# A fused two-layer inference kernel: where the squares of the second scan's RMS norm are summed

## The diff under test

Pool now adds the squares of the 16 tiles elementwise into a running sum of 128 x 384, which lies in two mask strips that are no longer read (the strips become one tensor for this). The first eight tiles are added between Pool's input tiles in the loop, the other eight after it, ahead of the last 20 of the 24 modulation column loads. PE makes one set of three products from the sum, at the eighth part of the output projection. ACT may overwrite a buffer of squares when Pool has added the tile two before. The cached part is brought into PSUM by transposes in place of products with the identity.

```diff
-SQ_LAG = 14
+SQ_AT = 7
...
-        strip_f = sb("strip_f", 3 * P)
-        strip_b = sb("strip_b", 3 * P)
+        strips = sb("strips", 6 * P)
+        strip_f, strip_b = strips[:, 0:3 * P], strips[:, 3 * P:6 * P]
+        sq_sum = (strips[:, 0:P], strips[:, 2 * P:4 * P])
...
-            def squares(c):
-                pe.wait_ge(sem("gsq_ready"), c + 1)
-                for t in range(NT):
-                    last = mm(msq_ps[:, t:t + 1], tile_of(b_sq[:, c % 2, :], t), mean_col[:, :], start=c == 0 and t == 0,
-                              stop=c == KE - 1, skip_group_check=True)
-                finish(last, msq_key if c == KE - 1 else None)
-                group["squared", c] = n_filled[0]
+            def squares():
+                pe.wait_ge(sem("sq_added"), KE)
+                key, ps = claim(pe, "single", bank=6)
+                for t, src in enumerate((sq_sum[0], sq_sum[1][:, 0:P], sq_sum[1][:, P:2 * P])):
+                    last = mm(ps[:, t:t + 1], src, mean_col[:, :], start=True, stop=True)
+                finish(last, key)
...
                         mm(y_ps[:, P * t:P * t + P], b_inter[:, g % 2, t - 1, P * (c % 4):P * (c % 4) + P], ident[:, :],
-                           start=t == 1, stop=False, skip_group_check=True)
+                           start=t == 1, stop=False, is_transpose=True, skip_group_check=True)
...
-                if m >= SQ_LAG and (m - SQ_LAG) % 2 == 0:
-                    squares((m - SQ_LAG) // 2)
...
             project_back("yB", "out", grid_rows, lambda k: pe.wait_ge(sem("gB_ready"), k + 1),
-                         norm_steps(2, 5, squares_left))
+                         norm_steps(2, 5, lambda stage, i: squares() if (stage, i) == (0, SQ_AT) else None))
...
+            def squared(c):
+
+                pool.wait_ge(sem("gsq_ready"), c + 1)
+                if c:
+                    pool.wait_ge(sem("sq_added"), c)
+                for out, src in zip(sq_sum, (b_sq[:, c % 2, 0:TP], b_sq[:, c % 2, TP:T])):
+                    if c:
+                        ins = pl.tensor_tensor(out=out, in0=out, in1=src, op=ALU.add)
+                    else:
+                        ins = pl.tensor_copy(out, src)
+                ins.then_inc(sem("sq_added"), 1)
+
             for c in range(13):
                 xdt(c)
+                if c >= 8:
+                    squared(c - 8)
             for g in range(G):
...
                 if g + 13 < KE:
                     xdt(g + 13)
+                    squared(g + 5)
...
-            columns(4)
+            columns(4, 0, 4)
+            for c in range(8, KE):
+                squared(c)
+            columns(4, 4)
             moe(1)
...
             def normed(c):
                 act.wait_ge(sem("g_ready"), c + 1)
                 if c >= 2:
-                    act.wait_ge(filled, group["squared", c - 2])
+                    act.wait_ge(sem("sq_added"), c - 1)
```

More of the change, by code:

```diff
@@ L1231, in z_part @@
                     used(n_slab_z)
-            def squares(c):
-                pe.wait_ge(sem("gsq_ready"), c + 1)
-                for t in range(NT):
-                    last = mm(msq_ps[:, t:t + 1], tile_of(b_sq[:, c % 2, :], t), mean_col[:, :], start=c == 0 and t == 0,
-                              stop=c == KE - 1, skip_group_check=True)
-                finish(last, msq_key if c == KE - 1 else None)
-                group["squared", c] = n_filled[0]
-            msq_key, msq_ps = claim(pe, "single", bank=6)
+            def squares():
[4 more added lines that the diff above has]
+                finish(last, key)
             for n in range(4):
```

## The program it belongs to

```python
# chunk scan, per direction: y = within-chunk part + cached part
y = jnp.einsum('bsrgh,brghp->bsghp', w, xc)
y = y + jnp.einsum('bsgn,bghpn->bsghp', Cc, hst) * jnp.exp(acs)[..., None]
...
y = yf + _flip(yb) + d_skip.reshape(G_B, HG_B)[..., None] * x
y = _rms_norm(y.reshape(bsz, l, E_B) * jax.nn.silu(z), norm_w)   # rsqrt(mean(y*y) + EPS), mean over 2048 channels
out = y.astype(h.dtype) @ w_out
```

## Baseline

| what | value |
|---|---|
| median of 3 runs | 1299.94 us (1296.19 to 1303.88) |
| profiled execution, its span | 1298.6 us |
| PE busy | 1200.2 us, 92% |
| DVE busy | 719.2 us, 55% |
| ACT busy | 381.5 us, 29% |
| Pool busy | 216.9 us, 17% |
| DMA, mean over the span | 221 GB/s |

### Profiler output for the unedited kernel

The page is one execution under the profiler, slowest core; times in us unless marked ns, Lnnn a source line. Parts: engine busy times, 40 slices in busy tenths (PEclk is TensorE's granted clock), DMA queues, the critical chain, the costliest instruction groups (busy, mean ns, idle before and its releaser), DMA issues.

```text
span 1298.6 us, 14659 instructions
## 1 busy us (share of the span) xinstructions
PE 1200.2 (92%) x5122; PEld 636.7 (49%) x5122; DVE 719.2 (55%) x1573; ACT 381.5 (29%) x828; POOL 216.9 (17%) x311
## 2 busy tenths in 40 slices
PE   6999989999999999899878899989999998899974
PEld 3555554664556444543324465656666543533321
DVE  0497676332472398731127894467886687551114
ACT  1434332222400101311115443445546310411111
POOL 5122400000010010002324200012334110010401
PEclk9999998889999999999988899999999999999996
DMA  9664112228495295499956532234434699199973
GB/s 379 251 210 162 66 33 98 97 89 250 174 393 195 84 373 206 167 418 425 425 217 244 206 119 81 98 110 151 150 119 154 230 365 401 49 398 425 425 273 145
DMA packets 76596, 287.54 MB, mean 221 GB/s; under 512 B 7676, under 2 KB 19196, under 8 KB 62700
## 3 DMA queue, kind: packets, MB, share of 16 engines
q1 hardware_dynamic: 42128, 185.35, 37.1%
q0 software_dynamic: 16928, 63.59, 13.3%
q10 hardware_dynamic: 17468, 37.67, 8.1%
HBM read 258.16 MB, written 28.43 MB: 221 GB/s over the span
## 4 chain that ended last, share of the span: by engine, by line
PE 62%; DVE 13%; DMA 11%; issue 8%; ACT 4%; SPq 1%; POOL 0%; ACTq 0%; DVEq 0%; POOLq 0%
PE bank L635 20%; PE bank L824 6%; DMA ring<-in_moe_gu 5%; PE bank L655 4%; PE bank L1040 4%; DVE arena L2041 3%; PE bank L1227 3%; PE bank L844 3%; PE bank L1076 2%; DVE arena L2654 2%; DMA arena<-in_ada_wT 2%; PE bank L928 2%; PE bank L970 2%; DMA ring<-in_b_w_out 2%; PE bank L1068 1%
## 5 line engine op out<-in xcount | busy, mean ns | idle before, releaser
L635 PE MATMUL bank<-hT,ring 128*128 128x384 f32 x896 | 299.0, 495 | 9.1 <-ACT arena L1649 4.8
L635 PEld LDWEIGHTS bank<-hT,ring 128*128 128x128 f32 x896 | 172.0, 194 | 128.3 <-issue 9.1
L655 PE MATMUL bank<-ring,arena 128*128 128x512 f32 (+1 forms) x512 | 172.3, 601 | 5.4 <-DMA ring<-in_b_w_out 3.3
L2041 DVE SCALAR_TENSOR_TENSOR arena<-arena 128x1024 f32<-128x1024 f32 x94 | 126.7, 1348 | 18.5 <-DMA arena<-in_ada_wT 11.4
L2082 DVE SCALAR_TENSOR_TENSOR arena<-arena,par 128x388 f32<-128x388 f32 x160 | 99.5, 624 | 59.6 <-ACT arena L1649 54.7
L655 PEld LDWEIGHTS bank<-ring,arena 128*128 128x128 f32 (+1 forms) x512 | 71.6, 193 | 96.2 <-issue 84.4
L824 PE MATMUL bank<-arena,hT 128*64 128x512 f32 (+2 forms) x384 | 101.2, 605 | 0.9 <-issue 0.9
L1227 PE MATMUL bank<-hT,ring 128*128 128x384 f32 x256 | 97.5, 507 | 0.8 <-ACT arena L1649 0.8
L1476 POOL DMA_DIRECT2D arena<-in_ada_wT x74 | 39.4, 535 | 243.0 <-DVE arena L2041 234.1
L1576 POOL TENSOR_TENSOR arena<-arena 128x192 f32<-128x192 f32 x64 | 42.8, 699 | 209.2 <-PE bank L1260 154.4
L2726 DVE TENSOR_TENSOR arena<-arena 128x1024 f32<-128x1024 f32 x32 | 41.6, 1301 | 35.3 <-ACT arena L1931 35.3
(11 more groups left out here) (430 smaller groups left out, 1674.1 us busy)
## 6 DMA issues: line engine op xcount, KB each, us to landing
arena<-in_moe_gu SPq DMA_DIRECT2D x50, 1024.0 KB, 15.7
arena<-in_ada_wT POOLq DMA_DIRECT2D x74, 512.0 KB, 6.1
arena<-in_moe_dn SPq DMA_DIRECT2D x28, 1024.0 KB, 16.1
ring<-in_b_w_in SPq DMA_DIRECT2D x40, 512.0 KB, 3.5
ring<-in_a_w_in SPq DMA_DIRECT2D x32, 512.0 KB, 6.9
ring<-in_moe_gu SPq DMA_DIRECT2D x14, 1024.0 KB, 18.7
arena<-acs_rows ACTq DMA_DIRECT2D x32, 384.0 KB, 3.6
yg<-arena ACTq DMA_DIRECT2D x18, 512.0 KB, 8.1
```

The source lines that it names most:

```text
L635: last = mm(keys[j][1][:, 0:T], w[:, k, P * j:P * j + P], hT[:, 4 * half + k, :], start=half == 0 and k == 0, stop=half == 1 and k == 3, s ...
L655: last = mm(keys[t][1][p:p + tokens.shape[1], :], tokens, w[:, j, :], start=k == 0, stop=k == KE - 1, skip_group_check=True)
L2041: ins = ve.scalar_tensor_tensor(out=products, in0=column_slot(i), scalar=1.0, in1=rows[:, v, :], op0=ALU.mult, op1=ALU.mult, accum_out=mod ...
```

## Timing with the edit

Slower: a run takes 0.67% more time than it did.

The changed kernel took 1310.53 us (median of 5 runs, 1309.04 to 1312.41) against 1300.17 us for the kernel before in the same comparison. The ratio is 1.0067, 95% interval 1.0047 to 1.0087: slower by about 9 us. The profiled execution of the changed kernel spans 1307.4 us, that of the kernel before 1298.6.

The account below looks back on a forecast made before the run. From step 14 the loop was taken as paced by VectorE's clamping and ScalarE's exponentials, TensorE rarely setting the pace; 1300 - 4 + 2 + 1 - 0.6 = about 1298 us, range 1289 to 1305.

Parts of the forecast that it names:

- 1 us lost: After the loop: VectorE may start its fifth column 1 us later, its load standing behind Pool's last additions.
- 0.6 us saved: Behind the diagonals: two sets of square products saved, 1.2 us, and one added; entered as 0.6 us off.
- 4 us saved in the loop: Loop: 3 us saved where TensorE is in the chain (first ten steps, four of the last), 1 us between.
- 2 given back to Pool: Loop: 2 us lost if half of Pool's 10 us of additions meets a VectorE clamp on the chain.
- The price of Pool's work: Loop: VectorE's clamps lose about 0.4 us for each microsecond of Pool's work beside them.
- half on the chain: Loop: half of Pool's 10 us of additions was supposed to meet a VectorE clamp on the chain.
- one more TensorE item of 0.6 us: Behind the diagonals: the one added set of square products, about 0.62 us of TensorE, against two sets saved.
- Pool's order: After the loop: the fifth column's load stands behind Pool's last additions, so that column may start 1 us later.
- The saving that VectorE swallows: First five projection parts: TensorE's 3 us saving is lost waiting for VectorE's diagonals, whose column sums don't get shorter.
- The strongest way to the slower side: Pool's additions delay VectorE's clamps throughout and late column loads starve it: 1307 us; slower by over 0.5% had 0.14.
- The fast rival: Loop: TensorE's occupancy is the real pace, 10 us come through, 1290 us; faster by over 0.5% had 0.24.

## Afterwards

### Why the prediction was wrong

The change took about 10 us of work off TensorE and made the kernel about 9 us slower (1310.53 us against 1300.17, ratio 1.0067), where 1298 us and a range of 1289 to 1305 had been given. The main cause is in the output projection behind the scan. There VectorE's 24 column sums and TensorE's projection parts run side by side and meet twice: at the gate rows, where TensorE needs diagonals that VectorE builds from its sums, and at the sum of squares, which VectorE reads from TensorE. The change made both meetings worse. With the one set of square products moved ahead of the gate rows the ratio fell from 1.0067 to 1.0032, with the early loads of the experts' weights held back to 1.0038, and with both to 1.0012. The stretch from the scan's last products to the expert routing grew from 105.5 to 115.5 us; the prediction's terms for it, 1 us lost and 0.6 us saved, come to 0.4.

**The loop: right in size, with a wrong reading behind it.** The prediction had 4 us saved in the loop and 2 given back to Pool. The loop became 1.7 us shorter. With the transposes alone it was 2.9 to 4.5 us shorter in three kernels; with Pool's sums alone it was 1.0 us shorter, which is hardly more than two executions of the same loop differ by (0.8 us). The price of Pool's work, 0.4 us of VectorE for each microsecond, had been read from six clamps that took 2.33 us against six that took 3.95 beside Pool. But Pool worked beside both, and six clamps without it took 1.26 us, so beside Pool the price was nearer 0.7 (2.7 us more, with 3.95 us of Pool beside them). All clamps of the loop together became only 0.9 us longer, so fewer of them met an addition than had been assumed. That the sum still came out was in part luck. At 0.4, and with half on the chain, another 13 us of idle additions on Pool would have cost 2.6 us; they made the loop 1.1 to 1.9 us longer.

**The single set of products: missed, and worth about half of the loss.** The prediction counted this set as one more TensorE item of 0.6 us. It did not ask who reads its result and when. VectorE reads the sum of squares in the midst of its column sums, two columns behind the diagonals, and takes the last ten only after that. In the changed kernel the set stood behind two projection parts at the eighth place, and VectorE waited 11.3 us for it, against 2.8 us before. With the set moved to the fifth part and nothing else changed, the wait was gone and the ratio fell from 1.0067 to 1.0032.

**The loads: missed.** The prediction took the DMA behind the diagonals as full, and as given. It was an effect of ScalarE's pace. Squaring had been held back by TensorE, 22.1 us in five waits, and the experts' weights may load only when ScalarE has scaled its last tile. With Pool in TensorE's place ScalarE was done some 23 us sooner, and the weights began at 1021 us instead of 1045, on top of VectorE's column loads. The span from first to last diagonals went from 31.6 to 36.6 us: 4.0 us of that are waits for columns, and the rest is Pool's last additions, which lengthened VectorE's first diagonals and first sum by 1.1 us. Holding the weights back took all of the 4.0 us away, while Pool's part became 1.8 us; the span was 33.4 us and the ratio 1.0038. The prediction named late column loads only for Pool's order, at 1 us; in the changed kernel that order delayed no load, since VectorE was itself waiting for the scan's last state stores to land, without which it doesn't begin its sums.

**The saving that VectorE swallows: right in kind, too small.** The prediction had TensorE save 3 us ahead of the gate rows and then wait for the diagonals as much longer, at no loss. It waited 11.9 us instead of 1.2. The wait had a price of its own. The granted clock was 0.77 from 1052 to 1078 us in the changed kernel, and the four gate products behind the wait took 3.78 us instead of 1.98, which is the step from 2.4 to 1.2 GHz. The 40 projection products behind them took 12.34 us, where two parts of 20 take 5.61 each at the upper clock. Together that is some 3 us. In the kernel before, where TensorE had waited 1.2 us, the clock was 1.00. With the square products at the fifth part and the gate rows moved two parts later, the wait was 0.2 us, the granted clock was 1.00 in that stretch, and the ratio was 1.0011 instead of 1.0032. These two intervals overlap, and TensorE met VectorE again further on, with a wait of 8.8 us and a low clock behind it, so what the wait at the gate rows cost the whole kernel is not shown by a run of its own.

**The rivals.** The strongest way to the slower side had been put at 1307 us, by clamps held up throughout and sums starved by column loads that stand behind Pool's additions. The starved sums came, but from the experts' weights and not from Pool's order; the clamps were not held up. So its time was close by luck. The fast rival, that TensorE's occupancy sets the loop's pace, holds for the transposes only in part.

Two causes are shown by runs of their own: the place of the square products and the early weights. The long wait at the gate rows with its low clock is shown by the rows; the early weights lengthen it, so part of its price is theirs. What stays open is the rest between the kernel with both cures (1.0012) and that with the transposes alone (0.9977), some 4.5 us, of which the intervals leave as little as 0.5 us sure. By the spans about 2 to 3 us of it is the loop (155.0 us against 151.8 to 153.4). Pool's last additions lengthened VectorE's instructions by 1.8 us there, but the stage behind the loop was not longer (109.4 us against 110.2), so it isn't shown that they cost the kernel time. The spans come from one execution of each kernel, and executions of the same kernel differ by a few microseconds.

The transposes are worth keeping. By themselves they gave 0.9977. VectorE's sums then began too late for TensorE, behind the landing of the last state stores, and with that wait moved behind the sums the kernel took 1294.18 us, ratio 0.996 (0.9945 to 0.9975). The same move alone in the kernel before gave 0.9994 (0.9981 to 1.0007), no gain. With the transposes it took away a wait of TensorE of 6.5 us and the low clock behind it; what it adds to them in time, some 2 us, is within the overlap of the two intervals.

### What to carry to other kernels

When work leaves an engine, list who read its result, at which place in that reader's order, and what the engine's slowness had been holding back: a load that starts sooner can starve one that matters more. Where two engines run side by side and meet, the work taken from the one that is not last buys only a longer wait at the meeting. On TensorE such a wait can bring the lower clock as well: in the changed kernel waits of 11.9 and 3.2 us did (four products in 3.78 us instead of 1.98, sixteen in 5.39 instead of 3.71), and the wait of 1.2 us in the kernel before did not. Before a sum is moved to Pool, look at what VectorE does at that time.

### What the runs showed of the hardware

Pool and VectorE slowed each other by more than I had reckoned. Twelve additions of 128 x 128 and 128 x 256 took 8.29 us with VectorE at rest for the first 5.8 us of them, and 14.18 us beside VectorE's two-input sums. The sums went from 1.23 to as much as 1.63 us each, and one in the changed kernel to 1.75. The Trainium skill, in "SBUF — State Buffer", section "Who interferes with whom", says that a VectorE instruction with two SBUF inputs contends with a Pool instruction that reads SBUF; the trace agrees. The Trainium skill's section "SBUF: two separate sides" of the same page also says that the one that starts first holds the port for its whole instruction while the other is blocked; no run here separates that from a shared rate. Six clamps took 1.27 us with Pool at rest, and 2.22 and 3.84 us on the chain where Pool was at work beside them.

A float32 transpose through TensorE is one matmul instruction where the product with the identity is two: two instructions a tile in place of four, 273 ns each. Sixteen tiles of it shortened the loop by 2.9 to 4.5 us against one execution of the kernel before, and by 2.1 to 3.7 us against an execution of the same loop that took 155.5 us.
